# Another order for the output matmuls of a gated-linear-attention stage inside a streaming encoder trunk

**Trace summary.** One profiled execution on the slowest core, in us unless ns is written; L12 is line 12 of the kernel. 1 busy time (PEld: TensorE's weight loads), 2 busy tenths in 40 slices (PEclk: granted clock), 3 DMA queues, 4 the chain that ended last, 5 costly groups with the idle time before them and its releaser, 6 DMA issues.

```text
span 1325.6 us, 24893 instructions
## 1 busy us (share of the span) xinstructions
PE 1237.7 (93%) x9673; PEld 1201.7 (91%) x9673; DVE 834.0 (63%) x1271; ACT 252.6 (19%) x502; POOL 690.9 (52%) x562
## 2 busy tenths in 40 slices
PE   4988899999999999999999986689999999999995
PEld 4886799999999999999999874489999999999995
DVE  6987677878777752227414767747877787772123
ACT  3014431121111110003012113522111211110000
POOL 6451255656565666665554332036656565656660
PEclk7998899999999999999999989999999999999997
DMA  5221123232322233333232211022332323223321
GB/s 204 80 72 33 32 68 95 79 95 79 95 79 88 86 96 96 93 94 100 90 110 83 65 49 32 1 75 81 94 95 79 93 82 90 84 80 96 95 79 69
DMA packets 34949, 108.92 MB, mean 82 GB/s; under 512 B 5920, under 2 KB 7728, under 8 KB 34896
## 3 DMA queue, kind: packets, MB, share of 16 engines
q1 hardware_dynamic: 28656, 102.51, 25.1%
q10 hardware_dynamic: 6240, 5.64, 1.3%
HBM read 103.00 MB, written 5.13 MB: 82 GB/s over the span
## 4 chain that ended last, share of the span: by engine, by line
PE 85%; DVE 11%; ACT 2%; issue 1%; DMA 0%; DVEq 0%; SPq 0%; ACTq 0%
PE psum L377 27%; PE psum L379 27%; PE psum L378 26%; DVE even_winsum L1234 1%; DVE odd_rope_swapped L1216 1%; ACT probs L994 1%; PE psum L560 1%; DVE sumsq L1072 1%; DVE rstd L1086 1%; DVE h_lo L1081 1%; DMA x<-in_x 0%; PE psum L389 0%; DVE even_diff L1237 0%; DVE gate_tmp L1388 0%; PE psum L662 0%
## 5 line engine op out<-in xcount | busy, mean ns | idle before, releaser
L377 PE MATMUL psum<-h_hi,w_hi 128*128 128x272 f32 x2096 | 614.6, 293 | 21.2 <-DVE h_lo L1081 17.4
L379 PE MATMUL psum<-h_hi,w_lo 128*128 128x272 f32 x2096 | 609.2, 291 | 0.0
L378 PE MATMUL psum<-h_lo,w_hi 128*128 128x272 f32 x2096 | 606.3, 289 | 0.0
L355 POOL TENSOR_TENSOR w_lo<-w_raw,w_hi 128x1024 fp32r<-128x1024 f32 x187 | 463.2, 2477 | 15.6
L377 PEld LDWEIGHTS psum<-h_hi,w_hi 128*128 128x128 f32 x2096 | 397.3, 190 | 25.2 <-issue 12.7
L378 PEld LDWEIGHTS psum<-h_lo,w_hi 128*128 128x128 f32 x2096 | 398.1, 190 | 0.3
L379 PEld LDWEIGHTS psum<-h_hi,w_lo 128*128 128x128 f32 x2096 | 397.1, 189 | 0.0
L352 POOL TENSOR_TENSOR tick<-tick 1x1 f32<-1x1 f32 x183 | 36.5, 200 | 577.2 <-PE psum L379 577.2
L377 PE MATMUL psum<-y_hi,w_hi 128*128 128x272 f32 x832 | 247.1, 297 | 7.0 <-DVE y_lo L1427 4.6
L379 PE MATMUL psum<-y_hi,w_lo 128*128 128x272 f32 x832 | 244.8, 294 | 0.0
L378 PE MATMUL psum<-y_lo,w_hi 128*128 128x272 f32 x832 | 243.7, 293 | 0.0
(11 more groups left out here) (192 smaller groups left out, 990.6 us busy)
## 6 DMA issues: line engine op xcount, KB each, us to landing
w_raw<-in_weights SPq DMA_DIRECT2D x187, 512.0 KB, 3.5
x<-in_x SPq DMA_DIRECT2D x4, 544.0 KB, 9.0
out_y<-x SPq DMA_DIRECT2D x8, 272.0 KB, 2.1
out_diff_v_new<-odd_dv ACTq DMA_DIRECT2D x1, 1024.0 KB, 4.7
out_diff_k_new<-odd_kT ACTq DMA_DIRECT2D x1, 1024.0 KB, 4.4
even_rope<-in_rope ACTq DMA_DIRECT2D x1, 544.0 KB, 10.1
odd_rope<-in_rope ACTq DMA_DIRECT2D x1, 544.0 KB, 3.8
consts<-in_consts ACTq DMA_DIRECT2D x1, 384.5 KB, 5.0
```

The source lines that it names most:

```text
L355: pool.tensor_tensor(w_lo[:, k], w_raw[:, k % RAW], w_hi[:, k].bitcast(F32), ALU.subtract).then_inc(w_ready, 1)
L377: pe.matmul(out, wh, xh[:, cols], start=first and n == 0, stop=False)
L378: pe.matmul(out, wh, xl[:, cols], start=False, stop=False)
L379: ins = pe.matmul(out, wl, xh[:, cols], start=False, stop=last and n == len(pairs) - 1)
```

**Starting point.**

- median of 3 runs: 1327.42 us (1323.59 to 1327.94)
- profiled execution's own time: 1327.42 us
- span of its profile: 1325.6 us
- TensorE (PE) busy: 1237.7 us, 93%
- VectorE (DVE) busy: 834.0 us, 63%
- GpSimd (POOL) busy: 690.9 us, 52%
- ScalarE (ACT) busy: 252.6 us, 19%
- chain that ended last: PE 85%, DVE 11%, ACT 2%
- mean granted TensorE clock: 0.976
- 690 to 780 us (in-projection with the GLA stages): PE 87.20 us busy of 90, granted clock 1.00
- line 662, whole kernel: 40 records, 702.1 to 772.4 us
- line 670, whole kernel: 72 records, 703.2 to 773.0 us

**Task.**

```python
def gla_chunked(q, k, v, log_a, s0):
    ...
    blk = min(CHUNK, l)                     # CHUNK = 64
    ...
    causal = jnp.tril(jnp.ones((blk, blk), dtype=bool))

    def step(state, inp):
        qb, kb, vb, gb = inp
        cum = jnp.cumsum(gb, axis=2)
        q_dec = qb * jnp.exp(cum)
        k_dec = kb * jnp.exp(-cum)
        att = jnp.where(causal, jnp.einsum('bhqd,bhkd->bhqk', q_dec, k_dec), 0.0)
        out = jnp.einsum('bhqk,bhkv->bhqv', att, vb) + jnp.einsum('bhqd,bhdv->bhqv', q_dec, state)
        last = cum[:, :, -1:, :]
        new_state = (jnp.exp(last[:, :, 0, :])[..., None] * state
                     + jnp.einsum('bhkd,bhkv->bhdv', kb * jnp.exp(last - cum), vb))
        return new_state, out

    s_fin, o = lax.scan(step, s0, (split(q), split(k), split(v), split(log_a)))

def odd_mixer(h, ...):
    z = h @ w_in
    ...
    og, s_new = gla_chunked(qg, kg, vg, log_a.reshape(b, l, H_C, DK_C), s_prev.astype(f32))
    og = rms_norm(og, gla_norm_w)
    ...
    y = jnp.concatenate([yc, yd], axis=-1) @ w_out
```

**Change tried.** In `stage_b` the two loops, first all value matmuls and then all state matmuls with the two row halves p in turn, become one loop over the four heads. Within it stand the head's value matmul and then its state matmuls. p is now the outer index, j the inner. Each head's value matmul has `start=True` (before: only j = 0), and each head's last state matmul has `stop=True` (before: only j = 1). The number, shapes and operands of the matmuls, and the waits and signals at both ends of the stage, stay as they are.

```diff
@@ -656,20 +656,19 @@
                 pe.wait_ge(st_ready, T_STATES[t] - (1 if t < 4 else 1))
                 if t >= 1:
                     pe.wait_ge(head_y, t)
-                for j in range(2):
-                    for p in range(2):
+                for p in range(2):
+                    for j in range(2):
                         e = 2 * p + j
-                        pe.matmul(psum[:, 2 + p, j * w:(j + 1) * w], o_cv[0:w, t, e * P:(e + 1) * P],
-                                  att_m[0:w, e * w:(e + 1) * w], start=j == 0, stop=False)
-                cw = min(w, CHUNK)
-                for cc in range(2 if t < 4 else 1):
-                    st = o_s_in if t == 4 else o_st[:, (2 * t + cc) % 4]
-                    for j in range(2):
-                        for p in range(2):
-                            at_ = j * w + cc * CHUNK
-                            ins = pe.matmul(psum[:, 2 + p, at_:at_ + cw], st[64 * p:64 * p + 64, j * P:(j + 1) * P],
+                        out = psum[:, 2 + p, j * w:(j + 1) * w]
+                        pe.matmul(out, o_cv[0:w, t, e * P:(e + 1) * P], att_m[0:w, e * w:(e + 1) * w],
+                                  start=True, stop=False)
+                        for cc in range(2 if t < 4 else 1):
+                            st = o_s_in if t == 4 else o_st[:, (2 * t + cc) % 4]
+                            cw = min(w, CHUNK)
+                            ins = pe.matmul(out[:, cc * CHUNK:cc * CHUNK + cw],
+                                            st[64 * p:64 * p + 64, j * P:(j + 1) * P],
                                             o_q[64 * p:64 * p + 64, j, c0 + cc * CHUNK:c0 + cc * CHUNK + cw],
-                                            start=False, stop=j == 1 and (cc == 1 or t == 4))
+                                            start=False, stop=(cc == 1 or t == 4))
                 ins.then_inc(og_ready, 1)
 
             in_projection(2, S_ODD_IN, EVEN_IN, ODD_IN, odd_side)
```

**Predicted.** TensorE was taken as the limit in the odd layer's in-projection. Lost overlap of 3.9 us and returns to 128 rows of 1.0 us summed to +4.9 us, giving 1332.3 us, range 1328.0 to 1335.0.

**After the run.** Change in run time: +1.2%.

The changed kernel is slower: 1342.05 us median of 5 runs (1341.65 to 1342.54) against 1326.69 us for the kernel before (5 runs, 1323.59 to 1327.94). The ratio is 1.0118, 95% interval 1.0107 to 1.0130, or +15.4 us. The profiled execution has a span of 1337.1 us (its own time 1338.91 us), with a mean granted TensorE clock of 0.970 against 0.976.

The account below looks back on a forecast made before the run.

Parts of the forecast that it names:

- TensorE is the limit and a delay there is passed on in full: In the odd layer's in-projection TensorE is busy 87.2 of 90 us; nothing absorbs a delay of it inside stage_b.
- The overlap of the two halves is lost: In stage_b, state matmuls of one p stand on one half in a row: 0.12 us each, 3.9 us in all.
- Returns from 64 to 128 rows: In stage_b, TensorE returns to 128-row matmuls four times a stage instead of once: 1.5 us, of which 1.0 counted.
- The way to the other side: Same-half matmuls in stage_b hide weight loads, keep 0.065 us; only returns remain, about +1 us, 1328.4 us; chance one in four.

**Why the prediction was wrong.**

The direction was right, the size was not. It forecast 1332.3 us with a range to 1335.0 and put +4.9 us on the change; measured were +15.4 us (1342.05 against 1326.69 us).

The main cause of the loss is the turn by turn of 128-row value matmuls and 64-row state matmuls. Their changes of row size added some 4.6 us to the five stages, and TensorE's clock, which fell at three of them, another 6.0 us. The lost overlap of the row halves, which the prediction had right, is the other 4.0 us. With the same order but all matmuls on 128 rows (a kernel that computes something else with as many matmuls), a middle stage took 2.86 us instead of 4.05, and the clock stayed at 1.00 up to the end of the last stage.

Point by point:

- **TensorE is the limit and a delay there is passed on in full.** Right. With the state block issued three times, the stages grew by 8.1 us and the piece from first to last stage by 8.0 us; that kernel's median was 8.5 us above the one before.
- **The overlap of the two halves is lost.** Right, in size too. It was priced at 3.9 us, 0.12 us a record on one half against 0.065 us. Small records on the same rows start 0.112 us apart, and in alternation two share that time (0.056 us each in a long block). The changed kernel therefore needs eight such intervals more in each of four stages and four more in the last: 4 x 0.90 + 0.45 = 4.0 us. That is a sum from the pace of records; no run took the whole overlap away by itself. With the state matmuls in two blocks, one for each half, a stage grew by only 0.49 us and the last by nothing, since the second half's block began beside the first. The 0.12 us was read from the last tile's value matmuls (1.07 us for 8, the entry after a wait included), which happen to have the same pace. The Trainium skill, in "TensorE: Matmul & The Clock Gate", Part 3, says that weight loads overlap running matmuls only where the row group differs. The trace agrees as far as alternating halves are the faster (0.056 against 0.112 us a record).
- **Returns from 64 to 128 rows.** This step failed. The prediction looked only at the one gap on leaving the stage, 0.23 us instead of 0.13, multiplied it by three, and then took off a third as double counting. But a run of 64-row matmuls costs at its entry, at its exit, and on the two value records that then stand alone (0.42 us where they take 0.28 in a run). With the halves still alternating, each added break cost 0.34 us. In the changed kernel three breaks more cost 4.05 - 2.17 - 0.90 = 0.98 us in a middle stage, 0.33 us each, and 2.74 - 1.64 - 0.45 = 0.65 us in the last, 0.22 us each. (There the value matmuls have 32 rows; none returns to 128, as the prediction had it for all five stages.) That is 4.6 us, against the 1.0 us counted. The Trainium skill, in "TensorEngine Tiling (Array Packing)", Key Properties, says that changing the tiling mode drains TensorE. By that rule the changed kernel drains at every head. The cost of 0.33 us at each break fits this; that it is a drain no run here shows.
- **The granted clock.** This step failed too: no term of the sum stood for it. The prediction took the full speed of the profile before (1.00 from 690 to 780 us) as given for the changed kernel, without a reason. In the changed kernel the clock fell to 1.2 GHz in or right behind the second, third and fourth of the five stages, while TensorE waited for nothing: of the 4.51 us of the second stage it was busy 4.51. This cost 6.0 us (14.65 less the 8.6 us by which the stages grew at full clock), more than the whole forecast. A dense stage of 3.96 us kept 1.00, three value runs with alternating halves brought one fall among the first four stages, and the head-by-head order brought the same three falls in two kernels. So that this order, taken in all stages, lowers the clock is shown, and not by the length of the stage. But one such stage alone, in the second tile, brought none, and behind the last stage the clock fell in six of the eight kernels, one of them with its last stage as before. What decides behind which stage it falls is open. The Trainium skill, "TensorE: Matmul & The Clock Gate", Part 1, ties the slow clock to an idle stretch of the engine. The profile shows none here; it shows fewer records in the time, but since the ends of matmul records are modelled, short pauses between them would not show.
- **The way to the other side**, that same-half matmuls would keep 0.065 us and leave only +1 us, did not happen: they start 0.112 us apart, and the switches alone were worth more than it allowed.

The three parts together, 4.0 us of lost overlap, 4.6 us of switching and 6.0 us of slow clock, are the 14.65 us between first and last stage. The rest, up to the 15.4 us of the medians, is within the scatter of the runs, and the clock behind the last stage adds to it: it averages 0.89 over the next 12.6 us in the kernel before, where it fell only once TensorE stood idle, and 0.79 over the next 14 us in the kernel after, where it fell under running matmuls.

**What to carry to other kernels.**

Matmuls with few rows are cheap in a block in which the row halves alternate, and dear when each is set between matmuls on all rows: count every change of row size in the new order, and price it with its entry, its exit and the neighbours on both sides, not by the one gap behind it. Read a pace from the starts of records, since a mean over a block can hide that a part of it overlaps. Then ask whether the new order thins out TensorE's work, even where it never waits, since a fall of the clock is paid for by the dense matmuls behind it. The busy share will not tell: PE counted as 100% busy in the stage in which the clock fell.

**What the runs showed of the hardware.**

- The granted clock fell to its lower level without a wait of TensorE in the stage, in or behind stages of 24 matmul records in some 4 us, at three of the first four stages; with 56 records in 3.96 us it stayed at 1.00, and so it did behind one such stage of 24 records alone.
- Small float32 records on the same rows start 0.112 us apart, on all 128 rows as on 64. Two on opposite halves share that time: 0.056 us each in a long block, 0.065 with the entry.
- The halves need not alternate one by one: with four records of one half and then four of the other, all eight took 0.57 us, as in alternation. With eight and eight only the middle overlapped (1.53 us against 1.04).
- A run of 64-row matmuls set between those on 128 rows costs 0.33 to 0.34 us more; between matmuls on 32 rows, 0.22 us.
- The head-by-head order, accumulating in the same psum columns one matmul after the other, cost nothing that shows where the row size stays the same.
